# A new order for the last prefix block of a streaming encoder, with the low halves of its own weights split elsewhere

## The edit

The last prefix iteration gets a step list of its own. The subtraction for a quarter's low half becomes a step (`split_own_lo`) apart from the copy of its high half (`split_own`). TensorE waits for high halves ahead of a half's first part and for low halves only ahead of its third; parts of the own and the sample rows interleave, so a bank is marked filled by its name. The loads of the last two quarters are issued at the `shift` step.

```diff
--- before.py
+++ after.py
@@ -237,6 +237,24 @@
     return [K["front"][:, 0:2 * D], K["rows"][:, 0:2 * D], K["ln"][:, :, :].rearrange("p a n -> p (a n)"), K["cT"][:, :, :].rearrange("p a n -> p (a n)")[:, 0:2 * D]]
 
 
+def last_iteration():
+
+    i, m = OWN - 1, OWN
+    part = lambda *vs: [("project_own", OWN if v < 3 or 6 <= v < 9 else SMP, v) for v in vs]
+    slot = lambda v: [("newton", i, v)]
+    at = lambda *names: [(name, m, None) for name in names]
+    own = lambda *names: [(name, i, None) for name in names]
+    scan = lambda name, c: [(name, i, c)]
+    split = lambda name, v: [(name, v, None)]
+    steps = own("grams") + part(0) + slot(0) + split("split_own_lo", 0) + part(1) + slot(1) + split("split_own_lo", 1) + part(3)
+    steps += slot(2) + at("latent") + part(4) + slot(3) + at("shift") + part(2) + slot(4) + at("lora", "key_squares")
+    steps += split("split_own", 2) + part(5) + slot(5) + at("turn_latent", "turn_lora", "shift_v") + slot(6) + at("lora_up")
+    steps += split("split_own", 3) + slot(7) + at("key_norm") + split("split_own_lo", 2) + part(6) + slot(8) + at("keys") + part(7)
+    steps += at("decay") + slot(9) + split("split_own_lo", 3) + part(9) + at("decay_out") + own("through") + slot(10)
+    steps += at("products") + part(10) + scan("scan_z", 0) + part(8) + scan("scan_sa", 0) + at("turn_b") + scan("scan_s", 0)
+    return steps + part(11) + scan("scan_z", 1) + at("turn_kt") + scan("scan_sa", 1) + scan("scan_s", 1)
+
+
 def prefix_iteration(i):
 
 
@@ -262,18 +280,9 @@
         elif done and v is not None and v < levels:
             steps.append((name, i, v))
 
-    def own_parts(*vs):
-        return [("project_own", OWN if v < 3 or 6 <= v < 9 else SMP, v) for v in vs]
-
-    own_columns = {0: own_parts(0), 1: own_parts(1), 2: own_parts(2) + [("split_own", 2, None)],
-                   3: own_parts(3) + [("split_own", 3, None)], 4: own_parts(4, 5), 5: own_parts(6), 6: own_parts(7),
-                   7: own_parts(8, 9), 8: own_parts(10, 11)}
-
     def project(v):
         if 0 <= f <= OWN:
             steps.append(("project", f, v))
-        if i == OWN - 1:
-            steps.extend(own_columns.get(v, []))
 
     def scan(name, c):
         if done and c < chunks:
@@ -356,9 +365,9 @@
     steps += splits(3, 4) + [("project", 0, v) for v in range(3, 6)] + splits(5) + [("project", 0, v) for v in range(6, 9)]
     steps += turn(1) + ln(2)
     early = set(steps)
-    for i in range(-1, OWN):
+    for i in range(-1, OWN - 1):
         steps += [s for s in prefix_iteration(i) if s not in early]
-    return steps
+    return steps + last_iteration()
 
 
 def late_schedule():
@@ -726,12 +735,14 @@
                 if s == "project_own":
                     half, part = v // 6, v % 3
                     if part == 0:
+                        pe.wait_ge(S("own_hi"), 2 * half + 2)
+                        PJ.fill(pe, (u, "own", half))
+                    if part == 2:
                         pe.wait_ge(S("own_lo"), 2 * half + 2)
-                        PJ.fill(pe, (u, "own", half))
                     last = project(PJ.bank((u, "own", half)), P if u == OWN else DEC_T + 1, hT if u == OWN else hTs,
                                    (own_hi, own_lo), part, slice(W * half, W * half + W))
                     if part == 2:
-                        PJ.filled(last)
+                        PJ.filled(last, (u, "own", half))
                 if s == "turn_latent":
                     wait_prepared(pe, "c_ready", u)
                     wait_prepared(pe, "kr_ready", u)
@@ -1247,7 +1258,7 @@
                         dve.wait_ge(S("const_landed"), 16)
                         begin_masks()
                         wait_weights(dve)
-                if s == "split_own":
+                if s == "split_own_lo":
                     dve.wait_ge(S("own_hi"), u + 1)
                     at = slice(C_OWN // 4 * u, C_OWN // 4 * (u + 1))
                     dve.tensor_tensor(own_lo[:, :, at], own_raw[u % 2][:, :, :], own_hi[:, :, at].bitcast(F32), ALU.subtract)\
@@ -1610,11 +1621,12 @@
                     PJ.wait_filled(sp, (OWN, "p", 0))
                     load_own(0)
                     load_own(1)
-                if s == "split_own" and u >= 2:
-                    sp.wait_ge(S("own_lo"), u - 1)
-                    load_own(u)
                 if s == "shift" and u < SMP:
                     shift(u)
+                if s == "shift" and u == OWN and not late:
+                    for j in range(2):
+                        sp.wait_ge(S("own_lo"), j + 1)
+                        load_own(j + 2)
                 if s == "shift_own" and u == SMP:
                     shift_own(u)
                 if late and s == "scan_s" and (u, v) == (OWN, 1):
```

## The computation

```python
def _project(xn, shift_prev, w_in, mu_shift):
    p = jnp.einsum('bld,dc->blc', xn, w_in)
    pr, pm = p[..., :C_RWKV], p[..., C_RWKV:]
    prev = jnp.concatenate([shift_prev.astype(pr.dtype), pr[:, :-1]], axis=1)
    return pr + mu_shift * (prev - pr), pm, pr[:, -1:]
...
    def step(S, inp):
        r_t, w_t, k_t, v_t, kk_t, a_t = inp
        sa = jnp.einsum('bhij,bhj->bhi', S, -kk_t)
        S = S * w_t[..., None, :] + sa[..., :, None] * (kk_t * a_t)[..., None, :] + v_t[..., :, None] * k_t[..., None, :]
        return S, jnp.einsum('bhij,bhj->bhi', S, r_t)
```

## Baseline

| what | number |
|---|---|
| time, median of 3 runs | 815.19 us (814.66 to 818.11) |
| the profiled execution's own time | 819.25 us |
| its span on the slowest core | 817.5 us (cores 809.0 to 817.5) |
| TensorE busy | 704.9 us, 86% |
| VectorE busy | 493.2 us, 60% |
| ScalarE busy | 308.4 us, 38% |
| 355 to 425 us: TensorE, VectorE, ScalarE busy | 54.12, 37.21, 26.10 us of 70 |

### Profiler output for the unedited kernel

How to read it: one execution, slowest core, us unless ns; L and a number is a source line. 1 busy time by engine, 2 the same in 40 slices (tenths; PEclk the granted TensorE clock), 3 DMA queues, 4 the chain that set the end, 5 groups by cost and what they waited for, 6 DMA issues and landing times. The chain is left out here.

```text
span 817.5 us, 19402 instructions; the slowest of 8 cores (809.0 to 817.5 us)
## 1 busy us (share of the span) xinstructions
PE 704.9 (86%) x8259; PEld 545.4 (67%) x8259; DVE 493.2 (60%) x987; ACT 308.4 (38%) x595; POOL 106.7 (13%) x118
## 2 busy tenths in 40 slices
PE   5687999999999999877977696988976949999993
PEld 2364777777777777654664374756744949999992
DVE  5684667777777777556433535252253777885646
ACT  4213234343434434343333122323143436664431
POOL 0301000000000000000101221011000006770000
PEclk9896989999999999897979757596797959999996
DMA  8610120202020104230026000520005927877700
GB/s 257 199 36 9 48 52 7 57 2 58 3 58 2 31 3 110 77 117 26 2 54 181 4 2 2 111 3 1 7 1 163 298 69 221 280 258 226 238 1 29
DMA packets 57692, 67.54 MB, mean 83 GB/s; under 512 B 20660, under 2 KB 48372, under 8 KB 57608
## 3 DMA queue, kind: packets, MB, share of 16 engines
q1 hardware_dynamic: 56948, 65.98, 28.2%
q10 hardware_dynamic: 660, 0.34, 0.2%
HBM read 59.95 MB, written 1.25 MB: 75 GB/s over the span
## 5 line engine op out<-in xcount | busy, mean ns | idle before, releaser
L1718 PE MATMUL c_b<-c_xT,c_w_hi 128*128 128x288 f32 x320 | 85.5, 359 | 8.9 <-DVE c_xT L1932 7.7
L998 ACT ACTIVATE k_work<-e_R 128x256 f32<-128x256 f32 (+5 forms) x109 | 44.5, 421 | 99.8 <-PE e_R L799 60.2
L1719 PE MATMUL c_b<-c_xT,c_w_lo 128*128 128x144 f32 x320 | 76.0, 237 | 0.0
L1718 PEld LDWEIGHTS c_b<-c_xT,c_w_hi 128*128 128x128 f32 x320 | 64.1, 200 | 9.5 <-issue 8.2
L1718 PE MATMUL c_b<-c_hid,c_w_hi 128*128 128x288 f32 x256 | 64.2, 346 | 1.7 <-POOL c_hid L1956 1.7
L1719 PEld LDWEIGHTS c_b<-c_xT,c_w_lo 128*128 128x128 f32 x320 | 65.1, 203 | 0.0
L691 PE MATMUL e_wide<-e_wh,e_hT_hi 128*128 128x480 f32 (+1 forms) x216 | 57.5, 409 | 7.4 <-ACT e_wh L998 4.7
L691 PE MATMUL e_wide<-e_wl,e_hT_hi 128*128 128x480 f32 (+1 forms) x216 | 58.2, 414 | 4.8 <-DVE e_wl L642 4.1
L799 PEld LDWEIGHTS e_R<-k_work 64*64 64x64 f32 x1792 | 44.5, 138 | 26.2 <-issue 17.9
L799 PE MATMUL e_R<-k_work 64*64 64x64 f32 x1792 | 54.9, 228 | 8.0 <-DVE k_work L1373 6.7
L1719 PE MATMUL c_b<-c_hid,c_w_lo 128*128 128x144 f32 x256 | 59.5, 233 | 0.0
(11 more groups left out here) (403 smaller groups left out, 1435.7 us busy)
## 6 DMA issues: line engine op xcount, KB each, us to landing
k_work<-w_up SPq DMA_DIRECT2D x6, 1024.0 KB, 6.2
k_work<-w_down SPq DMA_DIRECT2D x6, 1024.0 KB, 5.7
k_work<-w_all SPq DMA_DIRECT2D x5, 960.0 KB, 14.1
e_own_raw<-w_own SPq DMA_DIRECT2D x4, 1024.0 KB, 7.2
k_front<-w_up SPq DMA_DIRECT2D x3, 1024.0 KB, 5.8
k_rows<-w_up SPq DMA_DIRECT2D x3, 1024.0 KB, 5.6
k_ln<-w_down SPq DMA_DIRECT2D x3, 1024.0 KB, 5.5
k_cT<-w_down SPq DMA_DIRECT2D x3, 1024.0 KB, 5.3
```

The lines of the kernel that those rows point to most:

```text
L998: copy = lambda out, in_, **more: act.activation(out, in_, ACT.Copy, **more)
L1718: pe.matmul(bank[:, 0:2 * MINE], hi, x_.rearrange("p a n -> p (a n)"), start=first, stop=False, skip_group_check=True)
L1719: return pe.matmul(bank[:, 0:MINE], lo, x_[:, 0, :], start=False, stop=last, skip_group_check=True)
```

## On the chip

Change in run time: -1.2%.

The changed kernel takes 807.31 us (median of 3 runs, 805.72 to 807.96) where the kernel before took 815.19; the ratio is 0.9882, with a 95% interval of 0.9854 to 0.9909. All ratios leave out executions in which one die ran slower than the other; of those left, the kernel before had a median of 815.19 us here and 818.13 us beside the experiments, so a time from one series is set against the other by its ratio.

A forecast was written before the change was run, and what follows sets the result against it. The prediction took TensorE to set the pace in the last prefix block, with the Newton chain that VectorE and ScalarE feed. It summed 4 + 4 + 2 - 2 = 8 us won, for 807 us, range 803.5 to 812.

The forecast's parts named there:

- the entry: Start of the last prefix block: masks go ahead of the low halves, first part needs only high halves; 4 us won.
- the Newton chain: Last prefix block: the other two low halves move behind the Newton copies; 4 of TensorE's 5.8 us wait won.
- 2 us of clock: Stretch after the Newton-copy waits, at granted clock 0.50 before: without the waits some 2 us come back.
- 2 us for new waits: Low halves, 2.29 us each on VectorE between Newton slots, and small waits there and at the scans give back about 2 us.
- TensorE's 4.11 us wait for the low halves: Before TensorE's first own part: 4.11 us idle while VectorE spends 4.49 us on both low halves; part of the entry's 4 us.
- the weights loaded earlier: In the Newton chain: the new order was said to load the weights earlier; no separate size given.
- the slow first part: At the entry: eight products took 3.18 us instead of later parts' 2.1 us; included in the 4 us won.
- The rival: New block: granted clock falls to 0.50 for some 25 us, costing about 12.5 us against 8 won: 819.7 us; slower, chance 0.03.

## Afterwards

### Why the prediction was right

807 us was predicted, with 803.5 to 812, as 4 us at the entry, 4 us in the Newton chain, 2 us of clock, less 2 us for new waits. The time is 807.31 us. The direction and the mechanism held and the sum came out near; single terms missed by 1 to 3 us and made up for each other. Between the last state update and the late phase the gain was 5.3 us at the entry and 6.6 us of waits behind it, with 0.3 us back from the clock and 3.0 us given to new waits: 9.2 us where 8 were counted. That the median lies within 0.3 us of the forecast is luck.

**The main cause.** VectorE's queue no longer holds the low halves of the weights ahead of what the Newton iteration needs, and the parts of the own projection (eight products each) are ordered so that TensorE has work meanwhile. Between the last state update and the late phase, the eight cores' mean length fell from 61.04 to 51.88 us, and 7.35 of these 9.16 us are idle time of TensorE. With the first two low halves put back ahead of the masks the stretch took 56.79 us (813.3 us in all), with the old order of parts and steps 56.74 us.

**The entry: right direction, sized too small.** I counted 4 us. The first Newton copy came 8.91 us after the last state update before and 3.59 us after it now (means of the cores): 5.3 us, of which 3.77 us were idle time and 1.55 us busy time of slow products. I left some idle time ahead of slot 0, since masks and copies take 3.3 us and a part 2.1 us; there was none, because the part starts 0.7 us behind the masks.

**Which wait it was.** I began from TensorE's 4.11 us wait for the low halves, and only then named the masks. With the low halves ahead of the masks and no such wait, TensorE stood idle 3.68 us ahead of Newton slot 0, the iteration's first product group, instead, and with the wait back too its idle time in the stretch was 10.31 against 10.52 us. The wait was the visible end of VectorE's queue; taking it away alone won no idle time. It was not without effect: the stretch took 56.79 us without the wait and 58.83 us with it, 813.3 against 817.73 us in all, and that difference is busy time at a lower clock. The Trainium skill's page "Perfetto Trace Analysis", section "Optimization Strategy", says to look for the gaps of the busiest engine, find the semaphore that blocks each, and let those dependencies start sooner or end faster. These runs agree with its last part: letting the masks start sooner cut the idle time, dropping the one wait that the gap names did not.

**The Newton chain: right, with a step left out.** I counted 4 of 5.8 us of waits for the Newton copies as won by moving the last two low halves. All of these waits went: between the first Newton copy and the scans 6.60 us of idle time before (mean of the cores) became 3.02 us, none of it a wait for VectorE's Newton copies. With these two put back behind their high halves, the stretch became 3.5 us longer (1.6 idle, 1.9 busy). What I did not count is the order of the parts: in the old order, with the low halves split as now, the third part waited 4.45 us for the second low half, and the stretch took 4.9 us more. In the new order two parts of the sample rows, which need only high halves, fill that time. I also had the weights loaded earlier; the loads came later (6.24 us after the last state update on the slowest core, against 2.36 us before). In both kernels ScalarE went to these high halves straight from other work, so the loads decided nothing here.

**The clock: the term was too large.** I counted 2 us behind the waits, and the slow first part apart from that, at the entry. TensorE's busy time fell by 1.82 us for the same instructions, but 1.55 us of that lie at the entry; behind the first Newton copy it fell only from 42.12 to 41.85 us. On the one core whose clock stayed at 1.00 it was 39.79 us there; on the other seven, 41.3 to 43.8 us, a new spell at the lower clock took much or all of that back. The rival, in which the lower clock sets in for 25 us and the kernel gets slower, did not come: the granted clock of the stretch on core 2 rose from 0.88 to 0.95.

**Given back: too little, and for another engine.** I expected 2 us of small new waits at the slots and the scans. New were 3.02 us (mean of the cores), all for ScalarE: about 1.1 us for a Newton copy that stands behind the third high half, 0.2 us for another copy, and 1.42 to 1.86 us for the last high halves ahead of the seventh part. So the high halves, 1.90 us each on ScalarE, now stand in the chain as the low halves did on VectorE. Seven of eight cores had a spell at the lower clock around that last wait: on four it shows in the part behind the wait, on three it was there before the wait. The scans gave nothing back: TensorE was idle in them for 3.41 us before and 3.41 us after.

### What to carry to other kernels

When a wait of the bounding engine names a slow helper job, read the helper's whole queue: what stands behind that job may matter more than who waits for it. Place such jobs behind the copies that a dependency chain needs, and choose the order of independent work on the bounding engine so that what needs the job comes last. Compare idle and busy time of the stretch apart: here idle time shows the order, busy time the clock.

### What the runs showed of the hardware

The clock moved a short stretch by 3.6 us, as much as putting the last two low halves back did (3.5 us). In one execution of the kernel after, cores with the same work and nearly the same idle time had blocks of 49.99 us (core 1) and 53.55 us (core 5). Timeline and windows view of core 1, the products of `lora_up`, the part behind the new wait, and the block:

```profile
372.79 1.98 PE L764 MATMUL e_R<-k_front,k_work 65*128 65x512 f32 x4 [0.20 <-ACT k_work L1009]
...
377.26 2.10 PE L700 MATMUL e_wide<-e_own_hi,e_hT_hi 128*128 128x512 f32 x8 [1.86 <-ACT e_own_hi L1009]
...
377.26:379.36 2.10, 2.10 (x12) 1.49 (x15) 1.90 (x8) 0.22 (x1) 0.00 (x0) 1.00 0.00 0
...
353.13:403.12 49.99, 43.04 (x647) 27.84 (x638) 32.02 (x60) 20.09 (x40) 2.49 (x3) 1.00 0.15 47
```

and of core 5:

```profile
374.12 3.09 PE L764 MATMUL e_R<-k_front,k_work 65*128 65x512 f32 x4 [0.21 <-ACT k_work L1009]
...
379.69 3.78 PE L700 MATMUL e_wide<-e_own_hi,e_hT_hi 128*128 128x512 f32 x8 [1.42 <-ACT e_own_hi L1009]
...
379.69:383.47 3.78, 3.78 (x12) 2.55 (x14) 3.51 (x10) 0.22 (x1) 0.00 (x0) 0.50 0.02 4
...
354.40:407.95 53.55, 47.07 (x645) 30.03 (x638) 32.13 (x60) 20.10 (x40) 2.47 (x3) 0.88 0.14 44
```

The same eight products take 2.10 us at a granted clock of 1.00 (2.4 GHz) and 3.78 us at 0.50 (1.2 GHz), 1.68 us more; idle time in the block is 6.95 and 6.48 us. The Trainium skill, "TensorE: Matmul & The Clock Gate", section "Wait — 56ns, not 53.3ns?", gives 426.7 ns from start to start for 512 columns at the lower clock and 215.7 ns at the higher; for eight products that makes, as an estimate from that page, 8 x 0.211 = 1.69 us, and the trace agrees with its 1.68 us. On core 5 the clock had fallen already ahead of the wait, to 0.50 from 375 us of the span on: the products of `lora_up` took 3.09 us there against 1.98 us on core 1. So that wait did not bring it down. Why the clock fell on core 5 and not on core 1 is not settled by these runs.
